# The first expert's context rows are multiplied ahead, in a pass of their own

**Profiler page.** One profiled execution on the slowest core, in us unless ns is written; L12 is line 12 of the kernel. 1 busy time (PEld: TensorE's weight loads), 2 busy tenths in 40 slices (PEclk: granted clock), 3 DMA queues, 4 the chain that ended last, 5 costly groups with the idle time before them and its releaser, 6 DMA issues.

```text
span 1842.5 us, 37553 instructions
## 1 busy us (share of the span) xinstructions
PE 1782.4 (97%) x15484; PEld 739.9 (40%) x15484; DVE 1119.4 (61%) x3401; ACT 589.7 (32%) x1265; POOL 101.4 (6%) x86
## 2 busy tenths in 40 slices
PE   8999989993999999999999999999999999999998
PEld 8999867762222222222222222222222222222222
DVE  3766856666647474746556474747474664747474
ACT  3222446551323232233223232322232222323233
POOL 0000132204000000000000000000000000000000
PEclk9999989996999999999999999999999999999999
DMA  9644331236999999999999999999999999999992
GB/s 381 251 166 166 121 122 60 64 147 263 375 407 406 411 422 407 424 410 425 410 425 405 425 405 416 415 409 425 404 425 410 425 405 425 408 422 410 415 415 105
DMA packets 102986, 637.13 MB, mean 346 GB/s; under 512 B 11584, under 2 KB 21824, under 8 KB 30112
## 3 DMA queue, kind: packets, MB, share of 16 engines
q1 hardware_dynamic: 97696, 618.19, 81.8%
q0 software_dynamic: 4832, 16.50, 3.2%
q10 hardware_dynamic: 288, 0.03, 0.0%
HBM read 620.02 MB, written 13.88 MB: 344 GB/s over the span
## 4 chain that ended last, share of the span: by engine, by line
PE 74%; ACT 1%; DVE 0%; issue 0%; DVEq 0%; ACTq 0%
PE ps L1630 49%; PE ps L1645 25%; ACT place L1736 0%; ACT place L1732 0%; ACT place L1739 0%; ACT place L1734 0%; DVE place L1747 0%; PE ps L1614 0%; DVE place L1807 0%; DVE place L1823 0%; PE ps L1674 0%; DVE place L1804 0%; DVEq L1573 0%; ACT place L1729 0%; ACT place L1711 0%
## 5 line engine op out<-in xcount | busy, mean ns | idle before, releaser
L1630 PE MATMUL ps<-place 128*32 128x512 f32 x4872 | 530.2, 594 | 0.8 <-DVE place L1747 0.8
L1760 DVE STREAM_TRANSPOSE place<-place 32x64 f32<-32x64 f32 x2112 | 496.6, 235 | 32.8
L1630 PE MATMUL ps<-ring,place 128*32 128x512 f32 x3576 | 388.9, 592 | 0.0
L1630 PEld LDWEIGHTS ps<-place 128*32 128x32 f32 x4872 | 146.4, 110 | 378.4 <-issue 377.3
L1691 ACT ACTIVATE place<-ps 64x512 f32<-64x512 f32 x176 | 104.6, 594 | 499.9 <-PE ps L1630 499.9
L1645 PE MATMUL ps<-place 128*32 128x512 f32 x2424 | 263.5, 592 | 0.0
L1630 PEld LDWEIGHTS ps<-ring,place 128*32 128x32 f32 x3576 | 107.3, 110 | 276.4 <-issue 276.4
L1752 DVE TENSOR_TENSOR place<-ps,place 96x512 f32<-96x512 f32 x176 | 120.8, 687 | 132.3 <-ACT place L1692 129.8
L1645 PE MATMUL ps<-ring,place 128*32 128x512 f32 x1800 | 196.4, 592 | 0.0
L1777 DVE TENSOR_TENSOR place<-ps,place 64x512 f32<-64x512 f32 x15 | 10.2, 683 | 285.0 <-ACT place L1711 285.0
L1645 PEld LDWEIGHTS ps<-place 128*32 128x32 f32 x2424 | 72.7, 110 | 187.4 <-issue 187.4
(11 more groups left out here) (230 smaller groups left out, 1471.8 us busy)
## 6 DMA issues: line engine op xcount, KB each, us to landing
place<-in_w_exp SPq DMA_DIRECT2D x304, 1024.0 KB, 15.1
ring<-in_w_exp SPq DMA_DIRECT2D x224, 1024.0 KB, 15.3
ring<-in_w_late SPq DMA_DIRECT2D x16, 1024.0 KB, 11.3
ring<-in_w_in SPq DMA_DIRECT2D x12, 1024.0 KB, 6.7
ring<-in_w_ada SPq DMA_DIRECT2D x7, 1024.0 KB, 10.6
ring<-in_w_out SPq DMA_DIRECT2D x4, 1024.0 KB, 6.5
place<-in_near_bias SPq DMA_DIRECT2D x16, 256.0 KB, 3.4
ring<-in_xT SPq DMA_DIRECT2D x4, 640.0 KB, 9.2
```

The costliest lines, as they stand in the source:

```text
L1630: mm = eng.matmul((up_side(Q) if side else up_main(Q))[quad(q)], X[:, e % 2, half * HALF_K + k, quad(g)], w[:, k * 512:(k + 1) * 512], sta ...
L1760: ins = eng.transpose(hT[quad(q), b * FPC:(b + 1) * FPC, quad(g)], hid[quad(g), Q % 2, 2 * q * QUAD:2 * (q + 1) * QUAD])
```

**Starting point.**

| What | Number |
|---|---|
| Time, median of three runs (lowest to highest) | 1845.98 us (1843.43 to 1846.46) |
| Profiled execution: its time / its span | 1844.35 us / 1842.5 us |
| TensorE busy / VectorE / ScalarE / GpSimd | 97% / 61% / 32% / 6% |
| Chain that ended last: the gate and up matmuls (L1630) / the down matmuls (L1645) | 49% / 25% |
| One block's partial sums copied by ScalarE (L1691), first three starts | 464.98, 470.13, 475.28 us |
| One gate-and-up matmul instruction (L1630), mean | 594 ns |
| ScalarE copy of 32x512 (L1692) / scaling of 128x16 out of PSUM (L1683) | 590 ns / 377 ns |
| TensorE's granted clock, 430 to 455 us / 460 to 465 us / from 465 us on | 0.50 / 0.86 / 1.00 |
| TensorE busy, 440 to 450 us / 450 to 455 us | 0.31 us / 0.00 us |
| VectorE busy, 440 to 450 us | 8.98 us |
| Weight piece, issue to landing, median: 457 to 600 us / 1500 to 1800 us | 6.5 to 8.0 us / 17.5 to 17.9 us |

**Task.**

```python
def _expert_choice_ffn(h, w_router, w_gate, w_up, w_down):      # once for 128 context, once for 512 latent tokens
    cap = EC_CAPACITY_FACTOR * n // N_EXPERTS                   # 16 rows of context, 64 rows of latents for each expert
    aff = softmax(einsum("bnd,de->bne", h, w_router))
    g, idx = lax.top_k(swapaxes(aff, 1, 2), cap)                # each of the 16 experts picks its rows
    xs = h[idx]                                                 # (E, cap, 1024)
    a = einsum("becd,edf->becf", xs, w_gate)                    # 1024 -> 2816
    u = einsum("becd,edf->becf", xs, w_up)
    y = einsum("becf,efd->becd", silu(a) * u, w_down) * g[..., None]
    return zeros.at[idx].add(y)                                 # rows added back to their tokens
```

**Patch.** The context rows of expert 0 are found early, gathered on their own by GpSimd (16 rows), transposed, scaled by ScalarE and stored in X. `up_ahead` multiplies that one group with the 14 pieces that are already loaded, four blocks side by side in the four column groups: batch 0 (blocks 0 to 3) at the end of the routing's program block, ahead of the transpose of the search's result; batch 1 (blocks 4 to 6) as the first work of the experts' program block, ahead of the wait for the gathered rows. `keep_ahead` copies the results to SBUF. In blocks 0 to 6 of expert 0 the ordinary pass then has two rounds instead of three, ScalarE one copy less, and VectorE copies the kept sums into place before its addition. The zeroing of X's padding moves from the end of the search to an earlier place.

```diff
+AHEAD = 7
...
+        x_ctx = VS_flat[0:CAP_C, 0:D]
...
+        up_ctx = facc.rearrange("p t d -> p (t d)")[:, 0:AHEAD * 512].rearrange("p (b n) -> p b n", b=AHEAD)
...
+        def up_ahead(eng, batch, bank):
+
+            blocks = range(QUADS * batch, min(QUADS * (batch + 1), AHEAD))
+            for half in range(2):
+                for b in blocks:
+                    eng.wait_ge(exp_landed[2 * b + half], 16)
+                for k in range(HALF_K):
+                    kk = half * HALF_K + k
+                    for b in blocks:
+                        mm = eng.matmul(ps[quad(b % QUADS), bank, :], X[:, 0, kk, quad(2)],
+                                        exp_chunk(2 * b + half)[:, k * 512:(k + 1) * 512], start=(kk == 0), stop=(kk == KT - 1))
+            mm.then_inc(ctx_up_ready, 1)
+
+        def keep_ahead(eng, batch, bank):
+            eng.wait_ge(ctx_up_ready, batch + 1)
+            for b in range(QUADS * batch, min(QUADS * (batch + 1), AHEAD)):
+                ins = eng.activation(up_ctx[quad(2), b, :], ps[quad(b % QUADS), bank, :], ACT.Copy)
+            ins.then_inc(ctx_up_kept, 1)
...
                 eng.wait_ge(x1_stored, 16 * (END - 1))
+                eng.wait_ge(o_ready, UNITS - GROUPS)
+                eng.wait_ge(ctx_rows_known, 1)
+                eng.indirect_dma_start(x_ctx, None, x1_rows[0:CTX], bass.IndirectOffsetOnAxis(idxT[0:CAP_C, 0:1], 0)).then_inc(ctx_gathered, 16)
                 keep_rows(END - 1)
...
+                eng.wait_ge(ctx_known, 1)
+                eng.transpose(ps[0:CAP_C, 3, 0:E], spotF[0:E, CAP_L:CAP], ident[0:E, 0:E]).then_inc(ctx_spot_turned, 1)
...
                 project(END, 1, LAST_PART, bank=2)
+                eng.wait_ge(ctx_gathered, 16)
+                eng.wait_ge(o_done, UNITS)
+                for kk in range(KT):
+                    mm = eng.transpose(ps[:, O_BANK, kk * CAP_C:(kk + 1) * CAP_C], x_ctx[:, kk * P:(kk + 1) * P], ident[0:CAP_C, 0:CAP_C])
+                mm.then_inc(ctx_x_turned, 1)
                 turn_shares(END - 1, bank=3)
                 turn_norm(END)
                 route(END, bank=1)
                 turn_shares(END, bank=3)
+                eng.wait_ge(wide_read, 2 * END + 1)
+                for half in range(2):
+                    eng.wait_ge(x_scaled[half], HALF_K)
+                eng.wait_ge(pad_zero, 1)
+                up_ahead(eng, 0, 0)
                 eng.wait_ge(spot_done, 1)
                 eng.wait_ge(wide_read, 2 * END)
                 eng.transpose(ps[0:CAP, WIDE_BANK, 0:E], best[0:E, 0:CAP], ident[0:E, 0:E])
...
                 raise_logits(END - 1)
+                eng.wait_ge(ctx_x_turned, 1)
+                eng.wait_ge(max_done, 4 * UNITS)
+                for kk in range(KT):
+                    eng.activation(X[:, 0, kk, CAP_L:CAP], ps[:, O_BANK, kk * CAP_C:(kk + 1) * CAP_C], ACT.Identity,
+                                   bias=gB[:, kk, 0:1], scale=gA[:, kk, 0:1]).then_inc(x_scaled[kk // HALF_K], 1)
                 spread(END)
                 modulate(END, halves=(0,))
                 raise_logits(END)
+                keep_ahead(eng, 0, 0)
...
                 scale_heads(END, 0)
+                eng.memset(X[:, :, :, CAP:].rearrange("p e k s -> p (e k) s"), 0.0).then_inc(pad_zero, 1)
                 eng.wait_ge(o_ready, UNITS)
                 latent_outputs(UNITS - 1)
                 squares(END, 1)
                 shift_logits(END - 2)
                 scale_heads(END, 1)
+                eng.wait_ge(ctx_spot_turned, 1)
+                eng.tensor_copy(idxT[0:CAP_C], ps[0:CAP_C, 3, 0:E]).then_inc(ctx_rows_known, 1)
                 share(END - 2)
...
                 merge()
-                chain(eng.memset(X[:, :, :, CAP:].rearrange("p e k s -> p (e k) s"), 0.0))
                 eng.wait_ge(slots_turned, 1)
+                eng.wait_ge(ctx_gathered, 16)
                 eng.tensor_copy(idxT[0:CAP], ps[0:CAP, WIDE_BANK, E:2 * E]).then_inc(rows_known, 1)
...
+        LATENT_ROUNDS = (((0, 0), (1, 0), (0, 1), (1, 1)), ((0, 2), (1, 2), (0, 3), (1, 3)))
         UP_ROUNDS = (((0, 0), (1, 0), (2, 0), (2, 2)), ((0, 1), (1, 1), (2, 1), (2, 3)), ((0, 2), (1, 2), (0, 3), (1, 3)))
...
-            for v, s0, s1 in ((1, 0, CAP_L), (0, CAP_L, CAP)):
+            for v, s0, s1 in ((1, 0, CAP_L), (0, CAP_L, CAP))[0:2 if e else 1]:
...
+                up_ahead(eng, 1, 2)
                 eng.wait_ge(x_gathered[0], 16)
...
-                    for r, turn in enumerate(UP_ROUNDS):
+                    rounds = LATENT_ROUNDS if Q < AHEAD else UP_ROUNDS
+                    for r, turn in enumerate(rounds):
                         for q, (g, k) in enumerate(turn):
                             side = q >= 2 and g < 2
-                            first = half == 0 and (r == 0 or side)
-                            last = half == 1 and (r == 2 or (r == 1 and g == 2))
+                            first = half == 0 and not any(rounds[n][q][0] == g for n in range(r))
+                            last = half == 1 and not any(rounds[n][q][0] == g for n in range(r + 1, len(rounds)))
...
+                keep_ahead(eng, 1, 2)
...
-                    eng.activation(part[0:2 * QUAD, Q % 2, :], up_side(Q)[2 * QUAD:4 * QUAD], ACT.Copy)
-                    eng.activation(part[quad(2), Q % 2, :], up_main(Q)[quad(3)], ACT.Copy).then_inc(part_copied, 1)
+                    ins = eng.activation(part[0:2 * QUAD, Q % 2, :], up_side(Q)[2 * QUAD:4 * QUAD], ACT.Copy)
+                    if Q >= AHEAD:
+                        ins = eng.activation(part[quad(2), Q % 2, :], up_main(Q)[quad(3)], ACT.Copy)
+                    ins.then_inc(part_copied, 1)
...
-                    eng.tensor_tensor(both[0:SLOTS, Q % 2, :], up_main(Q)[0:SLOTS], part[0:SLOTS, Q % 2, :], ALU.add
+                    rows = slice(0, SLOTS if Q >= AHEAD else 2 * QUAD)
+                    if Q < AHEAD:
+                        eng.wait_ge(ctx_up_kept, 1 + Q // QUADS)
+                        eng.tensor_copy(both[quad(2), Q % 2, :], up_ctx[quad(2), Q, :])
+                    eng.tensor_tensor(both[rows, Q % 2, :], up_main(Q)[rows], part[rows, Q % 2, :], ALU.add
                                       ).then_inc(sum_ready, 1)
```

More of the change, by code:

```diff
@@ L126, in build @@
         V = take((TT + 1) * GROUPS * 256).rearrange("p (t i n) -> p t i n", t=TT + 1, i=GROUPS)
+        seam = take(3 * NEAR + 3 * 2 * NAK)
         h32 = take(2 * TOK).rearrange("p (b t) -> p b t", b=2)
@@ L132, in build @@
         P_ctx = Pb[:, 0, :].rearrange("p (u n) -> p u n", u=GROUPS)
-        seam = take(3 * NEAR + 3 * 2 * NAK)
         silu_rows = seam[:, 0:2 * D].rearrange("p (v d) -> p v d", v=2)
@@ L757, in build @@
         rowA, rowB = (far[:, 1, b * CAP_L:(b + 1) * CAP_L].bitcast(U32) for b in range(2))
-        VS = take(3 * GROUPS * P).rearrange("p (t i n) -> p t i n", t=3, i=GROUPS)
+        VS_flat = take(3 * GROUPS * P)
+        VS = VS_flat.rearrange("p (t i n) -> p t i n", t=3, i=GROUPS)
+        x_ctx = VS_flat[0:CAP_C, 0:D]
         O = (O_even, take(D))
@@ L800, in exp_chunk, with quad @@
             return extra[:, i, :] if i < EXTRA else ring[:, (FIRST + RING_FREED[i - EXTRA]) % RING, :]
+        def quad(q):
+            return slice(q * QUAD, (q + 1) * QUAD)
+        def up_ahead(eng, batch, bank):
[14 more added lines that the diff above has]
+            ins.then_inc(ctx_up_kept, 1)
         def issue_exp(eng, m):
@@ L807, in build @@
         rows_zero = sem("rows_zero")
+        x_scaled = [sem(f"x_scaled{i}") for i in range(2)]
+        ctx_known = sem("ctx_known")
+        ctx_spot_turned = sem("ctx_spot_turned")
+        ctx_rows_known = sem("ctx_rows_known")
+        ctx_gathered = sem("ctx_gathered")
+        ctx_x_turned = sem("ctx_x_turned")
+        pad_zero = sem("pad_zero")
+        ctx_up_ready = sem("ctx_up_ready")
+        ctx_up_kept = sem("ctx_up_kept")
         mod_copied = sem("mod_copied")
@@ L1469, in _ @@
                             pick(affT[0:E, 0:CTX], CAP_L + 8 * r, last=r == CAP_C // 8 - 1)
-                        chain(eng.tensor_copy(spotF[0:E, CAP_L:CAP], spot[0:E, CAP_L:CAP]))
+                        eng.tensor_copy(spotF[0:E, CAP_L:CAP], spot[0:E, CAP_L:CAP]).then_inc(ctx_known, 1)
+                        eng.wait_ge(ctx_known, 1)
                 def first_half(rounds):
@@ L1521, in build @@
         x_turned = sem("x_turned")
-        x_scaled = [sem(f"x_scaled{h}") for h in range(2)]
         part_copied = sem("part_copied")
@@ L1553, in build @@
                        ((0, 1, 0), (1, 1, 0), (0, 1, 1), (1, 1, 1)))
-        def quad(q):
-            return slice(q * QUAD, (q + 1) * QUAD)
         def up_main(Q):
```

**Outcome.** Run time stayed within half a per cent, up by 0.24%.

The changed kernel takes 1850.45 us (median of 14 runs, 1846.03 to 1853.89); the kernel before took 1846.38 us in the same number of runs. The ratio is 1.0024, with a 95% interval of 1.0017 to 1.0031: slower by about 4 us. The profiled execution took 1849.33 us, with a span of 1847.5 us.

A forecast was written before the change was run, and what follows sets the result against it. TensorE is busy without a gap from 457.8 us, so the end of expert 0's first seven blocks sets the time: 12 - 5 - 2 = 5 us slower with the meeting, 1 us faster without; forecast 1849.5 us, range 1841 to 1854.

The forecast's parts named there:

- GpSimd's 4.4 us of idle time at the end of the block: End of the routing's program block: GpSimd stood 4.4 us; if all engines meet there, batch 1 waits for the gathered rows.
- free passage: End of the routing's program block: engines don't meet, the fetch hides part of batch 1, expert 0 starts 6 us later.
- The start of expert 0: Expert 0's start after the routing: 12 us later than 457.8 us if all engines meet at the block's end.
- 2.7 us for the search: Last tile's normalisation: the square root ends about 2.7 us later, and the whole search moves with it.
- 8.7 us for batch 1: Batch 1 ahead of expert 0: eight steps of 0.86 us at full clock, but starting at half clock, about 8.7 us.
- 1.8 us for the copies: Behind batch 1: ScalarE copies three results, 1.8 us, before it scales the first rows.
- the shorter blocks: Expert 0's first seven blocks lose one round of three; block 7 ends about 5 us earlier after its first matmul, not 12.
- the clock: Expert 0's first block: if the clock has risen before, it no longer loses 2 us (7.2 us against 5.15 us).
- VectorE's cycle: Expert 0's first blocks: VectorE's own 4.6 us a block becomes 5.0 us with the new copy, so it can't follow TensorE.
- The delay of the last tile's root: Last tile's square root: eight scalings of 0.38 us and the table load come ahead, so it ends about 2.7 us later.
- The sum: Whole kernel: 12 - 5 - 2 = 5 us slower if all engines meet at the block's end, held for likelier.
- the one without it: Whole kernel: 6 - 5 - 2 = 1 us faster if the engines don't meet at the block's end.

**Why the prediction was right.**

It forecast 1849.5 us and held slower for the likeliest; measured were 1850.45 us. The terms one by one:

**The main cause: batch 1 (blocks 4 to 6, the second part of the work ahead) lies on the path.** It stands behind the end of the routing's program block, and the engines meet at that end: TensorE, GpSimd and SyncE go on there only when the last has arrived. GpSimd arrives last, because it has just issued the gather of expert 0's rows. Batch 1 was meant for the time in which that gather runs; TensorE stood still through it, and batch 1 started at 458.35 us, when the wait was over. Then it took 8.7 us ahead of the first ordinary matmul. ScalarE's copies of its results (1.8 us) stand there too, but run beside TensorE's transposes and lengthen the path by only 0.6 us. The prediction read the meeting from GpSimd's 4.4 us of idle time at the end of the block and held it for likelier than free passage; that reading was right. The runs show it three ways:

- With batch 1 left out and all the rest kept, the kernel took 1842.42 us, 8.0 us less than the changed one and 3.3 us less than the original.
- With batch 1 ahead of the block's end it started right behind the search; TensorE then passed the end in 0.35 us, GpSimd, whose next gather waits for nothing else, went on only then as well (460.79 us), and the time was 1844.97 us.
- With the gather issued behind the block's end, the engines went on 1.55 us after VectorE's last copy instead of some 5.6 us, and the time was 1845.53 us.

**The start of expert 0, forecast 12 us later than 457.8 us.** It came 11.9 us later, at 469.68 us: 2.5 us from the later end of the search (452.34 instead of 449.84 us), 8.6 us of batch 1, and the rest, nearly 0.8 us, mostly from ScalarE's copies ahead of the scalings. The prediction's own terms, 2.7 us for the search, 8.7 us for batch 1 and 1.8 us for the copies, add up to 13.2 us; why it makes 12 us of them it doesn't say. That 12 us is met so closely is in part luck: 0.85 us of the 2.5 us isn't the change's, as said below.

**The gain, forecast 5 us from the shorter blocks and 2 us from the clock.** From the first ordinary matmul to ScalarE's copy of block 7 it took 36.34 us instead of 43.24 us: 6.9 us. Two rounds of matmuls instead of three would give 12 us for the blocks alone; they don't, because VectorE's cycle is 5.06 us (forecast 5.0 us), while TensorE needs 3.64 us (forecast 3.43 us) and waits 1.42 us a block. With VectorE's copy of the kept sums given to ScalarE the period fell to 4.63 us, and the gain grew by 2.15 us.

**What batch 1 earns and costs.** Against the kernel without batch 1, it brings the first matmul 10.0 us later and shortens the eight blocks by 2.4 us, about 2 us of which is the clock, already risen when expert 0 starts (its first block takes 3.7 us instead of 5.8 us). Work ahead for blocks 4 to 6 is nearly worthless: done in three rounds a block takes TensorE 5.15 us, done in two it takes VectorE's 5.06 us, so less than 0.1 us a block is won. Whether batch 1 would pay behind batch 0, in the time in which TensorE waits for the search's result (5.5 us in the changed kernel), no run shows.

**The delay of the last tile's root, forecast 2.7 us: over-sized.** The delay comes from ScalarE's scalings of the context columns, which stand ahead of the root and push the load of its table behind the variance. The eight scalings took 2.16 us together, 0.27 us each instead of the 0.38 us that a row of another place had given, and the root began 1.44 us behind the variance instead of 0.03 us: 1.4 us. The forecast doesn't come out of its own rows either: scalings of 3.0 us and the load of 1.28 us, begun where the load began before (419.89 us), end 1.6 us behind the old start of the root. That the search's result still came 2.5 us later in the profiled execution is only in part the change's: 0.85 us of it stood already at 397 us, ahead of its first new instruction, and 0.3 us came up between there and the variance. The load of the root's table behind the scalings took 1.28 us. The Trainium skill's page "ScalarE activation tables: per-element evaluation and per-set limits", section "What a function is on this engine", has two functions in different sets one table load of 1283 ns apart, and the trace agrees, with 1.28 us. The Trainium skill's page "ScalarE: Activation LUTs", section "Table sets: the hidden batching unit", gives about 2.7 us for one; here 1.31 us lie between the end of the last scaling (423.82 us) and the start of the root, and the trace decides.

**The sum** with the meeting was 5 us slower, the one without it 1 us faster, and the forecast of 1849.5 us lies between them, 3.5 us above the median known then (1845.98 us). Measured, the search ended 2.5 us later, the first ordinary matmul came another 9.4 us later behind it, and the blocks won 6.9 us, in all 5.0 us, the difference of the two profiled spans. Without the 0.85 us that isn't the change's it is 4.1 us, the difference of the medians. The experiment with four blocks ahead and no batch 1 was expected 2.4 us below the original, and came out 3.3 us below.

**What to carry to other kernels.**

Before putting work into a wait, look at whether its engine is free there. In this kernel the engines meet at the end of a program block, and GpSimd, having just issued a gather, brings it late, so work meant to run beside the gather belongs ahead of that end, or the gather behind it. And where work is pulled ahead to shorten a stage, the engine that is second there sets how much of it pays: here four of the seven blocks won 4.5 us of the 6.9 us, and the other three brought 2.4 us, nearly all of it the clock, and cost 10 us.

**What the runs showed of the hardware.**

GpSimd's gather takes 3.7 to 4.4 us from issue to landing when the other queues are nearly idle (80 rows of 4 KB), 0.92 to 0.98 us of which it is shown busy. The Trainium skill's page "DMA: Bandwidth & Descriptors", section "Anatomy of one DMA — SWDGE (gpsimd) path", has 2.0 us plus the bytes over 436 GB/s for one; an estimate from that page is 2.75 us for these 320 KB, less than any of the traces shows.

In the changed kernel the rows landed 3.9 us after the issue (453.39 us), and TensorE went on 1.1 us behind the landing, at 458.35 us; in the kernel with VectorE's copy given to ScalarE, 3.7 us after the issue (455.24 us) and again 1.1 us behind it, at 460.06 us. In both, TensorE's first work there waits for no row. That would fit a GpSimd that waits at the end of the block for the landing, and with no such end between them it issued two gathers 0.30 us apart. But no run separates the landing from the rest of the gather; that the freshly issued gather makes the difference, the run with the gather behind the block's end does show.
